# Four half products summed in the same 64 columns of PSUM

**Trace summary.** One profiled execution on the slowest core, in us unless ns is written; L12 is line 12 of the kernel. 1 busy time (PEld: TensorE's weight loads), 2 busy tenths in 40 slices (PEclk: granted clock), 3 DMA queues, 4 the chain that ended last, 5 costly groups with the idle time before them and its releaser, 6 DMA issues.

```text
span 1887.7 us, 50278 instructions
## 1 busy us (share of the span) xinstructions
PE 1748.4 (93%) x21758; PEld 1453.9 (77%) x21758; DVE 1487.6 (79%) x1738; ACT 1309.6 (69%) x1716; POOL 353.0 (19%) x323
## 2 busy tenths in 40 slices
PE   6999999997778949999999999999999999999995
PEld 3595876685554438889898898898898898898983
DVE  5367677528883569788899899899899899899986
ACT  6345544227662246777988988988988988988895
POOL 2000000000000037532221221221231231231220
PEclk9999999999999969999999999999999999999997
DMA  6114111162207568999999999999999999999995
GB/s 193 35 34 140 29 41 40 33 154 93 68 24 279 166 211 321 353 335 359 384 383 379 388 390 384 392 390 384 393 390 381 394 389 377 392 389 378 365 371 219
DMA packets 170668, 510.63 MB, mean 271 GB/s; under 512 B 35660, under 2 KB 50284, under 8 KB 170400
## 3 DMA queue, kind: packets, MB, share of 16 engines
q1 hardware_dynamic: 153376, 465.50, 65.9%
q0 software_dynamic: 15920, 37.73, 7.7%
q10 hardware_dynamic: 1152, 4.19, 0.5%
HBM read 466.92 MB, written 36.01 MB: 266 GB/s over the span
## 4 chain that ended last, share of the span: by engine, by line
PE 37%; DVE 33%; ACT 13%; issue 9%; DMA 2%; POOL 2%; SPq 2%; DVEq 0%; another core or an unknown queue 0%; ACTq 0%; POOLq 0%
DVE RP L1389 21%; PE PS L1853 12%; PE PS L1610 7%; ACT RP L925 6%; PE PS L1616 5%; PE PS L1757 5%; PE PS L1662 4%; ACT RT L962 2%; DVE RW L1481 1%; ACT RT L967 1%; DVE RX L1252 1%; POOL table L681 1%; DVE RW L1492 1%; PE PS L1915 1%; DVE RW L1485 1%
## 5 line engine op out<-in xcount | busy, mean ns | idle before, releaser
L1853 PE MATMUL PS<-RT,RP 128*128 128x148 f16 (+20 forms) x15552 | 908.0, 221 | 15.2 <-DVE RP L1389 7.4
L1853 PEld LDWEIGHTS PS<-RT,RP 128*128 128x128 f16 x15552 | 900.9, 98 | 22.0 <-issue 18.2
L1389 DVE SCALAR_TENSOR_TENSOR RP<-RP 128x2048 f16<-128x2048 f32 x256 | 570.5, 2282 | 50.4 <-ACT RP L925 50.4
L925 ACT ACTIVATE RP<-RP 128x2048 f16<-128x2048 f32 x256 | 473.2, 1910 | 19.8 <-PE PS L1853 18.5
L925 ACT ACTIVATE RP<-RX 128x2048 f16<-128x2048 f32 x128 | 241.1, 1916 | 74.5 <-PE PS L1853 71.5
L1389 DVE SCALAR_TENSOR_TENSOR RP<-RX,RP 128x2048 f16<-128x2048 f32 x128 | 288.5, 2284 | 4.8 <-ACT RP L925 4.8
L1610 PE MATMUL PS<-RX,RW 128*128 128x512 f16 x768 | 172.9, 384 | 3.0 <-DVE RW L1072 3.0
L1915 PE MATMUL PS<-RP,RT 128*128 128x512 f16 x720 | 157.9, 379 | 4.2 <-DVE RT L1498 4.1
L1610 PEld LDWEIGHTS PS<-RX,RW 128*128 128x128 f16 x768 | 75.5, 99 | 91.1 <-issue 4.4
L814 ACT ACTIVATE RP<-PS 128x512 f32<-128x512 f32 (+1 forms) x56 | 33.1, 595 | 158.1 <-PE PS L1610 86.8
L1915 PEld LDWEIGHTS PS<-RP,RT 128*128 128x128 f16 x720 | 69.2, 98 | 92.5 <-issue 9.3
(11 more groups left out here) (293 smaller groups left out, 1972.7 us busy)
## 6 DMA issues: line engine op xcount, KB each, us to landing
RP<-in_w_gate_up SPq DMA_DIRECT2D x128, 2048.0 KB
RX<-in_w_down SPq DMA_DIRECT2D x32, 2048.0 KB
RX<-in_w_down SPq DMA_DIRECT2D x32, 1536.0 KB
RX<-in_w_down SPq DMA_DIRECT2D x32, 512.0 KB
RT<-in_w_in SPq DMA_DIRECT2D x27, 256.0 KB, 2.8
RQ<-in_w_in SPq DMA_DIRECT2D x27, 256.0 KB, 2.9
shifted_dram<-lrow_dram SPq DMA_DIRECT2D x8, 576.0 KB, 11.1
RP<-in_x SPq DMA_DIRECT2D x8, 512.0 KB, 8.4
```

The costliest lines, as they stand in the source:

```text
L925: act.activation(to[:, 0, 2 * h:2 * h + 2, :], src[:, 2 * h:2 * h + 2, :], ACT.Copy, scale=WS).then_inc(hi_done, 1)
L1389: dve.scalar_tensor_tensor(to[:, 1, 2 * h:2 * h + 2, :], src[:, 2 * h:2 * h + 2, :], WS, to[:, 0, 2 * h:2 * h + 2, :], ALU.mult, ALU.subtr ...
L1853: mm = pe.matmul(to, w[:, a, k, P * f:P * (f + 1)], moving[:, b, kk, :], start=(first and m == 0), stop=(final and m == 2))
```

**Timings so far.**

| what | value |
|---|---|
| median of 3 runs | 1892.86 us (1891.03 to 1895.59) |
| profiled execution, its time and span | 1887.7 us (no other time of it is given) |
| PE busy | 1748.4 us, 93% |
| DVE busy | 1487.6 us, 79% |
| ACT busy | 1309.6 us, 69% |
| mean granted TensorE clock | 0.980 |

**Computes.**

```python
scores = jnp.einsum('bhrnqe,bhrnke->bhrnqk', qb, kk).astype(jnp.float32) * (hd ** -0.5)
scores = scores + bias[None, :, None, None]
scores = jnp.where(valid, scores, -1e30)
m = jnp.max(scores, axis=-1, keepdims=True)
p = jnp.exp(scores - m)
z = jnp.sum(p, axis=-1, keepdims=True)
out = jnp.einsum('bhrnqk,bhrnke->bhrnqe', p, vv.astype(jnp.float32)) / z
```

**Patch.** Each key block takes four products of 64 columns instead of two of 128: both halves of the probabilities with both halves of the values, all accumulated in the same 64 columns of PSUM. A quad takes 256 columns of its bank instead of 512. VectorE reads the sums from PSUM in the one operation that scales and writes the rows; the copy and the addition before it are gone, and the reciprocal is waited for by itself.

```diff
             def put_o(quad):
                 h, t = quad // 2, 4 * (quad % 2)
-                dve.reciprocal(az[:, 4 * quad:4 * quad + 4], az[:, 4 * quad:4 * quad + 4]).then_inc(dve_step, 1)
-                steps[0] += 1
+                link(dve.reciprocal(az[:, 4 * quad:4 * quad + 4], az[:, 4 * quad:4 * quad + 4]))
                 dve.wait_ge(pv_done, 4 * quad + 4)
-                v = PS[:, 6 + quad % 2, :].rearrange("p (n m d) -> p n m d", n=4, m=2)
-                link(dve.tensor_copy(osum, v[:, :, 0, :]))
-                link(dve.tensor_tensor(osum, osum, v[:, :, 1, :], ALU.add))
-                dve.scalar_tensor_tensor(OT[:, t:t + 4, HD * h:HD * h + HD], osum, 1.0 / PSCALE,
+                sums = PS[:, 6 + quad % 2, 0:4 * HD].rearrange("p (n d) -> p n d", n=4)
+                dve.scalar_tensor_tensor(OT[:, t:t + 4, HD * h:HD * h + HD], sums, 1.0 / PSCALE,
                                          az[:, 4 * quad:4 * quad + 4].unsqueeze(2).to_broadcast([P, 4, HD]),
                                          ALU.mult, ALU.mult).then_inc(att_o, 1)
...
-                to = PS[:, 6 + quad % 2, P * (a % 4):P * (a % 4 + 1)]
-                for b in range(n + 1):
-                    for m in range(2):
-                        mm = pe.matmul(to, PT[a % 2][:, m, P * b:P * (b + 1)], VW[:, b, h, :],
-                                       start=(b == 0 and m == 0), stop=(b == n and m == 1))
+                to = PS[:, 6 + quad % 2, HD * (a % 4):HD * (a % 4 + 1)]
+                parts = [(b, m, v) for b in range(n + 1) for m in range(2) for v in range(2)]
+                for b, m, v in parts:
+                    mm = pe.matmul(to, PT[a % 2][:, m, P * b:P * (b + 1)], VA[:, b, h, v, :],
+                                   start=((b, m, v) == parts[0]), stop=((b, m, v) == parts[-1]))
                 mm.then_inc(pv_done, 1)
```

More of the change, by code:

```diff
@@ L163, in build @@
         VA = halves_of(words("va"), "p (t h m d) -> p t h m d", t=TT, h=AH, m=2)
-        VW = halves_of(words("va"), "p (t h n) -> p t h n", t=TT, h=AH)
         mixH = halves_of(words("qh"), "p (f m s) -> p f m s", f=4, m=2)
@@ L192, in build @@
         PT = [halves_of(RX[:, 5120 + 1024 * b:5120 + 1024 * (b + 1)], "p (m n) -> p m n", m=2) for b in range(2)]
-        osum = RT[:, 8192:8448].rearrange("p (n d) -> p n d", n=4)
         H = RX[:, :].rearrange("p (t d) -> p t d", t=TT)
```

**Effect.** Faster: a run takes 0.56% less time than it did.

The changed kernel took 1878.21 us (median of 5 runs, 1873.0 to 1885.45) beside 1892.86 us before (5 runs, 1887.64 to 1895.61). The ratio is 0.9944, with a 95% interval of 0.9925 to 0.9963: 7 to 14 us faster, 10.6 us in the middle. The two medians alone show 14.7 us, because those few runs of before came out high: 26 later runs of it have a median of 1889.04 us.

The account below looks back on a forecast made before the run. The prediction took VectorE as attention's first limit, TensorE a near second. Gain 9.6 us, less 1.3 for finer products and 1 for other waits, about 7 us off 1892.9: likeliest 1885.7 us, range 1879.5 to 1891.5.

Parts of the forecast that it names:

- the main term: Attention's VectorE: copy and add removed, 16 times each, free 13.3 us, of which 9.6 us lie on the path.
- 1 us taken off for other waits: Attention: some of the VectorE gain is replaced by waits on ScalarE or TensorE, say 1 us.
- VectorE is the first limit: Attention: VectorE's low-half and bias lines hold the largest chain shares; TensorE is a near second, its value products 8.3%.
- The 0.85 us said to lie in the open at the end of the stage: End of attention: the last 0.85 us of the 9.6 us VectorE gain lies in the open.
- The remaining operation keeps its time on PSUM: Attention's third output operation per quad: keeps 256 columns and should keep its 425 ns, now reading PSUM.
- Four products of 64 columns cost little more than two of 128: Attention's value products: 1152 steps of 32 ns, 36.9 us, against 576 of 57 ns, 32.8 us; 4 us more TensorE.
- A third of the added 4 us on the path, 1.3 us: Attention's TensorE: about a tenth to a third of the 4 us added is on the path, say 1.3 us.
- What follows keeps its length: After attention: what follows starts when attention ends and keeps its length.
- The other side: 64 columns at the price of 128: Attention's matmuls: each costs 57 ns for its weight load; TensorE gains 33 us, stage some 8 us, 1901 us; slower 0.12.

**Why the prediction was right.**

**Main cause.** The two VectorE operations per quad that went lay nearly whole on the path that sets the length of attention. With them removed and the products left at 128 columns (the rows then lack what the low half of the values adds), attention took 148.2 us instead of 159.4 us and the program 0.9937 of its time (0.9919 to 0.9955); with the products split and the two operations kept 160.6 us and 1.0000 (0.9984 to 1.0015); with the whole change 148.9 us and 0.9944 (0.9925 to 0.9963). The forecast was 7 us faster; measured were 10.6 us (7 to 14 us). Its mechanism held; its two largest errors, the main term 1.6 us too small and 1 us taken off for other waits, went the same way.

**VectorE is the first limit.** Right. It is busy for 127.1 of the 159.4 us before, more than TensorE's 115.8 us or ScalarE's 106.4 us, and the chain through attention has its two long lines in front, 14.9% and 12.0%. That attention moves nearly no data is loosely said (the DMA share was 0.21 there, at 69 GB/s), but VectorE waited for a transfer only once, for 4.6 us at the start of the stage, and for 4.7 us after the change.

**The two operations take 13.3 us, and 9.6 us of it lie on the path.** Right in kind, too small. It was read from 60 us of chain, where the two operations hold 6.6%, and put on 145 us of attention. The chain over the whole stage gives 7.0% of 159.4 us, 11.2 us, and the removal alone gave 11.2 us; so close a match of single profiles is partly luck. The 13.3 us left out that the reciprocal would no longer overlap the operation behind it: VectorE's busy time fell by 12.3 us. The 0.85 us said to lie in the open at the end of the stage are right: TensorE's idle time ahead of the last turns fell from 1.43 to 0.59 us. The sum had no term for the clock there, which gave about 0.4 us more.

**The remaining operation keeps its time on PSUM.** Right: 425 ns from SBUF before, 425 ns from PSUM after.

**Four products of 64 columns cost little more than two of 128.** Right. The router's logits gave 32 ns a step, an average that took in one tile of eight at a granted clock of 0.50; here 32 products took 1.12 us with a latency of 0.195 us, so (1.12 - 0.195) / 31 = 29.8 ns. Four steps are 119 ns for a key block, and two of (1.07 - 0.224) / 15 = 56.4 ns are 113 ns: with 288 key blocks 1.9 us more of TensorE, not 4 us. The Trainium skill has this in "VectorE: DVE Perf Modes", in the cycle table of the section on the TRN2 errata: a matmul takes the larger of 60 cycles and 6 plus its columns, by which an estimate at 2.4 GHz is 29 ns for 64 columns, 56 ns for 128 and 25 ns for 32; this case's steps of 29.8, 56.4 and 25.0 ns agree.

**A third of the added 4 us on the path, 1.3 us.** The number is right by luck, two errors that cancel. The finer products alone made attention 1.2 us longer (160.6 us), of which some 0.3 us are the last turns of the output rows, which ran for longer at the low clock (1.97 us against 1.70 us); beside the kernel with the two operations gone they made it 0.7 us longer. But the added work was 1.9 us and not 4 us, so between a third and six tenths of it arrived. The program's time did not move measurably (ratio 1.0000, 0.9984 to 1.0015).

**1 us replaced by other waits.** No run shows this term, and none is fine enough to rule it out. The removal alone gave the full 11.2 us that the chain had shown, with VectorE busy 12.1 us less, so its idle time grew by 0.9 us. VectorE's wait for the products was there before the change and moved from the copy to the surviving operation, 3.1 us before and 3.7 us after. Without the term, and with the measured sizes, the sum is 11.2 - 1.2 = 10 us; the stage gave 10.5 us.

**What follows keeps its length.** Right within what single profiles show. The projection took 123.9 us before and 123.4 us after. The experts took 1182.4 us before and 1178.7 us after, but the profiles of the other four kernels, with the same code there, lie at 1182.3, 1178.7, 1178.2 and 1183.7 us, and the timed differences (0, 11.9, 6.4 and 3.6 us under the kernel before, from the ratios times 1890 us) follow the attention stage (1.2 us over, then 11.2, 6.5 and 3.8 us under) without them.

**The other side: 64 columns at the price of 128.** It did not happen, a step took 29.8 ns and not 57 ns. Had it happened, it would have cost less than was said. Products split further to 32 columns gave TensorE 23 us more work, and the stage grew by 6.7 us, a share of 0.29. An estimate from that share: 1152 steps of 57 ns are 33 us more than before, of which about 10 us would arrive, against 11.2 us gained. The time would have been about that of before and not 8 us over it. No run tried it at that size: the kernel with 32 columns carries 25 us more of TensorE than the one before, not 33 us, and took 0.9981 of its time (0.9967 to 0.9995). The share may well grow with the load.

**Not settled.** Whether both removed operations were worth the same. With one copy put back attention took 152.9 us, 4.0 us over the changed kernel; with two operations and the same fine products 160.6 us, 7.7 us more. The kernel in the middle ran with one stretch of low clock fewer than the changed one and two fewer than the other. By an estimate from the third head, where one of these stretches lies, and from the end of the stage, where the other does, that is worth about 0.4 us on the first difference and 0.9 us on the second, less than their gap of 3.7 us; the timed runs are too coarse to say whether the rest is real.

**What to carry to other kernels.**

Sum partial products in PSUM rather than on VectorE where VectorE leads the chain: on this core a matmul of 64 columns costs about half of one of 128 (29.8 against 56.4 ns a step), so splitting is nearly free at 64 and stops being so at 32 (25.0 ns). Count a wait that the change adds, too: here the reciprocal's took back about 1 of 13.2 us. Read the share of an operation on the chain over the whole stage, not over 60 us of its 159 us, and give an allowance for replacement waits only with a row it can be checked against. Engines that hand work on to one another have slack even when equally busy: in the changed kernel VectorE was busy for 114.8 us and TensorE for 116.4 us of 148.9 us, and when products of 32 columns added 23 us to TensorE a share of about 0.3 arrived.

**What the runs showed of the hardware.**

A short idle of TensorE inside attention brought the granted clock down in one profile and not in another. In the kernel before, TensorE sat idle for 2.87 us ahead of 475.25 us; in the kernel with the copy put back for 2.54 us at the same place in the work, ahead of 471.99 us. The two stretches in windows of 2 us (window, its length, then PE, PEld, DVE, ACT and POOL busy with their instructions, the granted clock, the DMA share and GB/s), first the kernel before, then the one with the copy:

```profile
472.00:474.00 2.00, 0.38 (x7) 0.20 (x4) 2.00 (x3) 0.46 (x2) 0.00 (x0) 1.00 0.02 4
...
476.00:478.00 2.00, 2.00 (x17) 1.77 (x16) 1.16 (x2) 0.95 (x2) 0.00 (x0) 0.53 0.91 350
478.00:480.00 2.00, 1.73 (x9) 1.26 (x7) 0.69 (x1) 1.18 (x3) 0.00 (x0) 0.62 0.37 145
```

```profile
470.00:472.00 2.00, 0.01 (x1) 0.04 (x1) 2.00 (x5) 0.73 (x1) 0.00 (x0) 1.00 0.01 4
472.00:474.00 2.00, 1.64 (x31) 1.51 (x31) 1.04 (x5) 1.49 (x4) 0.00 (x0) 1.00 0.85 231
474.00:476.00 2.00, 1.28 (x10) 1.02 (x10) 1.02 (x3) 1.16 (x3) 0.00 (x0) 1.00 0.72 293
```

Before, the clock goes to 1.2 GHz while the work that had waited runs, and the eight turns of the output rows there take 1.94 us; in the other kernel it stays at 2.4 GHz and the eight take 1.06 us. So one such stretch costs TensorE 0.9 us on that group alone; of the stage such a stretch was worth about 0.4 us, an estimate from the length of the third head: there the kernel with the copy is 0.1 us longer than the changed one (19.61 against 19.52 us), and in the heads where both ran at the same clock mostly 0.4 to 0.6 us. The length of the idle does not explain it by itself: the changed kernel had a stretch at 1.2 GHz at the same place after an idle of 2.08 us. Ahead of the last turns of the output rows the clock had fallen in the two kernels that keep three operations per quad, with TensorE idle for 1.43 us, and not in the other four, with 0.59 to 1.05 us. These are single profiles, and what decides was not tried.

Below 64 columns a matmul's step hardly gets shorter: from 128 to 64 columns it falls by 26.6 ns (64 columns at 2.4 GHz are 26.7 ns), and from 64 to 32 by 4.8 ns, where 32 columns would be 13.3 ns. The Trainium skill, "TensorE: Matmul & The Clock Gate", section Back-to-back issue gap, gives about 81 ns as the sustained spacing of products of 128 columns, each with its weight load; here every product had its own weight load and the spacing was 56.4 ns, so the measurement decides.
